# Weight loads of the first experts in another order around the last stores of a hybrid attention and MoE step

**Profiler page.** One profiled execution on the slowest core, in us unless ns is written; L12 is line 12 of the kernel. 1 busy time (PEld: TensorE's weight loads), 2 busy tenths in 40 slices (PEclk: granted clock), 3 DMA queues, 4 the chain that ended last, 5 costly groups with the idle time before them and its releaser, 6 DMA issues.

```text
span 724.5 us, 11934 instructions
## 1 busy us (share of the span) xinstructions
PE 701.2 (97%) x3839; PEld 552.4 (76%) x3839; DVE 560.9 (77%) x877; ACT 451.8 (62%) x708; POOL 148.7 (21%) x154
## 2 busy tenths in 40 slices
PE   7899999999999999999998999999999999999994
PEld 4677887887778778788887888888888888888841
DVE  5865866866858885373785999999999999999757
ACT  7555354453465642221334988889888888898745
POOL 1110010110110111000013243333333333331114
PEclk9999999999999999999999999999999999999998
DMA  9992930330311637514346999999999999998758
GB/s 351 269 304 71 204 87 0 87 87 0 87 59 66 236 110 273 199 59 138 124 165 241 416 410 404 400 387 376 405 384 395 377 394 396 368 401 333 269 201 337
DMA packets 79642, 178.78 MB, mean 247 GB/s; under 512 B 41184, under 2 KB 45224, under 8 KB 71416
## 3 DMA queue, kind: packets, MB, share of 16 engines
q1 hardware_dynamic: 70104, 160.79, 60.8%
q0 software_dynamic: 9216, 16.93, 6.2%
q10 hardware_dynamic: 288, 0.62, 0.3%
HBM read 159.58 MB, written 35.37 MB: 269 GB/s over the span
## 4 chain that ended last, share of the span: by engine, by line
PE 56%; issue 32%; DVE 4%; DMA 3%; POOL 2%; ACT 1%; POOLq 0%; SPq 0%; DVEq 0%
PE psZ L1225 24%; PE psS L1252 12%; PE psZ L1006 11%; PE psT L768 4%; PE psOG L1078 1%; DMA yy<-y_d 1%; DMA wi_raw<-w_in 1%; PE psOG L768 1%; POOL st L2453 1%; PE psT L1063 1%; DVE x1a L2426 1%; DVE wo_lo L1905 1%; DMA xg<-h_d,idx_src 1%; PE psZ L1243 0%; POOL st L2452 0%
## 5 line engine op out<-in xcount | busy, mean ns | idle before, releaser
L2158 DVE TENSOR_TENSOR wg_lo<-wg,wg_hi 128x1024 fp32r<-128x1024 f32 x128 | 150.6, 1218 | 3.1 <-ACT wg_hi L1361 2.9
L1361 ACT ACTIVATE wg_hi<-wg 128x1024 fp32r<-128x1024 f32 x128 | 128.8, 1061 | 4.5 <-PE psZ L1225 2.6
L1225 PE MATMUL psZ<-wg_hi,xg_hi 128*128 128x512 f32 x256 | 103.0, 402 | 0.6 <-ACT xg_hi L1361 0.6
L1225 PE MATMUL psZ<-wg_hi,xg_lo 128*128 128x512 f32 x256 | 100.6, 393 | 0.0
L1225 PE MATMUL psZ<-wg_lo,xg_hi 128*128 128x512 f32 x256 | 100.5, 393 | 0.0
L832 PE MATMUL psZ<-wi_hi,xT_hi 128*128 128x512 f32 (+1 forms) x256 | 96.6, 377 | 2.6 <-DVE wi_lo L1758 2.6
L832 PE MATMUL psZ<-wi_lo,xT_hi 128*128 128x512 f32 (+1 forms) x256 | 93.6, 366 | 0.0
L832 PE MATMUL psZ<-wi_hi,xT_lo 128*128 128x512 f32 (+1 forms) x256 | 93.6, 366 | 0.0
L2497 POOL DMA_INDIRECT y_d<-y_t,idx_dst x32 | 50.9, 1590 | 187.7 <-ACT y_t L1361 187.7
L2312 DVE TENSOR_TENSOR wd_lo<-wd,wd_hi 128x2048 fp32r<-128x2048 f32 x31 | 71.1, 2293 | 21.3 <-ACT wd_hi L1361 21.3
L2493 POOL DMA_INDIRECT xg<-h_d,idx_src x32 | 57.6, 1800 | 23.8 <-issue 15.2
(11 more groups left out here) (320 smaller groups left out, 1320.9 us busy)
## 6 DMA issues: line engine op xcount, KB each, us to landing
wg<-w_gate SPq DMA_DIRECT2D x32, 1024.0 KB
wg<-w_up SPq DMA_DIRECT2D x32, 1024.0 KB
wd<-w_down SPq DMA_DIRECT2D x32, 1024.0 KB, 12.7
y_d<-wo_stage SPq DMA_DIRECT2D x1, 4608.0 KB
mix_d<-mix_t SPq DMA_DIRECT2D x9, 512.0 KB, 3.2
m_t<-mix_d SPq DMA_DIRECT2D x9, 512.0 KB, 3.7
h_d<-h_t SPq DMA_DIRECT2D x9, 512.0 KB, 3.5
wi_raw<-w_in SPq DMA_DIRECT2D x4, 1024.0 KB, 14.5
```

The costliest lines, as they stand in the source:

```text
L1225: last = nc.tensor.matmul(psZ[z][:], a[:, c, :], w, start=(n == 0), stop=(n == 3 * DC - 1))
L1361: return nc.scalar.activation(out, in_, ACT.Copy)
L2158: tt(wg_lo[k][:, :, c, :], wg[k][:, :, c, :], wg_hi[p][:].bitcast(F32), ALU.subtract).then_inc(s_wgl, 1)
```

**Starting point.**

| | us |
|---|---|
| median of 3 runs (725.05 to 726.25) | 725.64 |
| the profiled execution, its own time | 726.25 |
| span of the profiled execution | 724.5 |
| TensorE matmul busy (share of the span) | 701.2 (97%) |
| VectorE busy | 560.9 (77%) |
| ScalarE busy | 451.8 (62%) |
| GpSimd busy | 148.7 (21%) |

**Computes.**

```python
z = rmsnorm(x) @ w_in                        # q, k, v, u, v_g in one projection
x = x + concat([attention(q, k, v), gmlp(u, v_g)]) @ w_out
h = rmsnorm(x)
# router: best of 4 groups, then the best 2 of its 8 experts
for e in range(32):
    hid = silu(h @ w_gate[e]) * (h @ w_up[e])        # 1024 -> 256
    y = y + combine[:, e:e + 1] * (hid @ w_down[e])  # 256 -> 1024
return rmsnorm(x + y), ...                           # and new k, v, gMLP rows
```

**Change tried.** The load of expert 1's down weights no longer stands in stage 2, behind a wait for `s_u`; it now follows expert 1's gate and up weights after the last output projection, ahead of the last store of h. The load of expert 2's gate and up weights moves ahead of the wait for expert 0's gather. Everything else keeps its place.

```diff
                     load_expert(0)
-                    sp.wait_ge(s_u, T)
-                    load_down(0, 1, 1, s_wd[1])
                 elif t == 6:
                     sp.dma_start(rows(mix_d, T_P), mix_t[:]).then_inc(s_mix, 16)
...
             sp.wait_ge(s_op, 2 * T)
-            load_gate_up(0, 1, 1, s_wg[1])
+            load_expert(1)
             store_h(T_P)
+            load_gate_up(0, 2, 2, s_wg[2])
             sp.wait_ge(s_ga[0], 16)
-            load_gate_up(0, 2, 2, s_wg[2])
             load_down(0, 2, 2, s_wd[2])
             load_expert(3)
```

**Outcome.** Change in run time: +0.75%.

The changed kernel takes 729.98 us (median of 5 runs, 728.38 to 732.06) against 725.05 us for the kernel before beside it (724.74 to 726.25), 4.9 us more. Over all 16 executions of the changed kernel on record (728.38 to 733.12) the ratio is 1.0075, 95% interval 1.0055 to 1.0095: slower by about 5 us. The profiled execution took 731.23 us, with a span of 729.5 us, 5.0 us more than that of before.

A forecast was written before the change was run, and what follows sets the result against it. The prediction took TensorE to bound the kernel from the first expert on, with expert 0's gather on the path before it. Store +0.3 and gather +1.0 on 725.6 gave 726.9 us, range 725.6 to 728.6.

The forecast's parts named there:

- The place: The change was forecast to act between the end of the output projection and the first expert.
- earlier weights gain nothing: Expert stage and projection: TensorE is full there, so earlier weights and down weights taken out give nothing back.
- the last store of h, +0.3 us: Before the first gather: store lands near 383.3 in place of 380.8, about when the gather starts, costing 0 to 0.5 us.
- the gather beside a load, +1.0 us: Expert 0's gather shares DMA engines with expert 2's gate and up load until some 388.4: about 1 us more, not 6.
- the sum: Forecast total: +0.3 for the store, +1.0 for the gather, nothing back: 725.6 + 1.3 = 726.9 us.
- the slower case: First gather moves nothing until the load has drained, landing near 390.3 in place of 387.7: +2.6 us, 728.2 us.

**Why the prediction was wrong.**

**Forecast and outcome.** 726.9 us was forecast, 1.3 us more, just inside 0.2%; the kernel took 729.98 us against 725.05, a ratio of 1.0075 (1.0055 to 1.0095). The place was right; the cost there was not.

**The main cause.** The first gather of expert 0's rows is issued later and takes longer, and TensorE, which waits for it, then starts on a lower clock. From the projection's end to the first expert matmul it took 17.17 us before and 22.05 us after, 4.88 us more: 1.86 until the gather is issued, 1.63 in the gather, 1.39 behind it.

**Right: earlier weights gain nothing.** The experts' loop took 302.89 us before and 302.85 us after. Taking the down weights out of the projection gained nothing either: from the first store of h to the projection's end it took 110.05 us before (262.88 to 372.93) and 110.02 after (264.31 to 374.33).

**Wrong: the last store of h, +0.3 us.** It was argued that this store landed at about 380.8, when the DMA engines fell idle, and so could come 2.5 us later at almost no cost. The list of transfers gives its landing: 5.7 us after its issue, at 383.3, which is where the forecast put it only after the change. That left about 0.4 us until the tables released the gather. The mean share of the 16 engines had misled: it falls at 380.8, but not to nothing.

```profile
380.50:381.00 0.50, 0.00 (x0) 0.00 (x0) 0.47 (x2) 0.49 (x2) 0.00 (x0) 1.00 0.43 172
381.00:381.50 0.50, 0.00 (x0) 0.00 (x0) 0.47 (x2) 0.50 (x4) 0.00 (x0) 1.00 0.06 8
...
382.50:383.00 0.50, 0.50 (x8) 0.50 (x6) 0.30 (x2) 0.00 (x0) 0.00 (x0) 1.00 0.04 16
383.00:383.50 0.50, 0.50 (x7) 0.50 (x6) 0.47 (x5) 0.00 (x0) 0.00 (x0) 1.00 0.00 0
```

(windows of the kernel before; the last two columns are the DMA share and GB/s). A share of 0.06 is about one engine of 16. From 381 to 383 SyncE's queue still moved nine packets, 0.03 MB, the last near 382.7; nine is a sixteenth of the 144 packets that the store ahead of it, the only transfer of its stretch (366 to 371 us), took. So, it seems, the last sixteenth of the store went nearly 2 us behind the rest, and the store landed some 0.5 us after its last packet; why that part was late is not shown. The Trainium skill (DMA: Bandwidth & Descriptors, Anatomy of one DMA) says, of transfers issued from GpSimd, that the semaphore can't be raised until the last byte is confirmed in the target memory; this store, issued from SyncE, also landed behind its last packet and not with it.

So the store had no 2.5 us of slack. The 1 MB ahead of it made it land 2.2 us later, near the 2.5 us estimated, and 1.86 us of that was paid. With only the down weights moved, and nothing queued behind the store, the store took 7.90 us and the gather was issued 12.85 us after the projection's end (11.04 before, 12.90 with the whole change). With only the gate and up weights moved it was issued at 11.05 us.

**Undersized: the gather beside a load, +1.0 us.** It was 1.63 us more, of two kinds. One is the sharing that the sum meant. With only the gate and up weights moved, the gather was issued as early as before and its rows were there after 5.31 us in place of 3.72; the DMA engines were 1.01 busy as it was issued. With that load issued only once the store had landed, so that all of it lay beside the gather, the gather took 7.75 us and the kernel 734.33 us, a ratio of 1.0103. There the gather's first packets came only some 3.4 us after its instruction on GpSimd had ended (some 0.5 us in the kernel before), when four fifths of the load were through. That is close to the slower case that the prediction priced at +2.6 us, a gather that waits until the load has drained; in the changed kernel the load was all but through 1.4 us after the gather's instruction, and less was lost. The Trainium skill (DMA: Bandwidth & Descriptors, Issuing engines are not separate DMA queues) says that transfers from SyncE and from GpSimd run on the same 16 engines and interleave; the trace agrees for the load's end, where packets of both queues stand side by side.

The other kind was not in the sum: the late gather's own instruction took 1.96 us in place of 1.24, 0.72 more, which leaves 0.9 for the sharing. On idle engines, with only the down weights moved, it took 2.01 us. In both it began during VectorE's subtraction of the weights' high part and ended 1.10 us after it; the gather of the kernel before came ahead of that step. No run moved this step, so the cause is read from the traces and not tested.

**Missing: the clock.** The sum took TensorE's own work after the gather as fixed. TensorE had no work for 4.45 us, and the granted clock then stood at 0.52 and 0.63 of full speed over the next two stretches of 2 us; the transposes took 1.97 us in place of 1.09. With 18 more filler matmul calls in the changed kernel, store and gather stayed as late, the clock stayed at 1.00, and the 3.80 us from transposes to expert matmul went back to 2.41, its value before. The kernel then took 729.84 us, a ratio of 1.0039 (1.0020 to 1.0058) against 1.0075 (from 1.0055) without the fillers; the two were not measured side by side, so the gain in time is not settled. The Trainium skill (TensorE: Matmul & The Clock Gate, What's actually happening) calls 1.2 GHz the default that activity releases to 2.4 GHz; the trace shows the fall after the wait and full speed again from 396 on.

**How the parts add up.** Each moved load costs alone: in the traces the stretch from the projection's end to the first expert matmul was 21.45 us with the down weights alone, 4.28 more than before, and 19.68 us with gate and up alone, 2.51 more, against 4.88 more with both. The two don't add, as both lengthen the gather (by 0.83 and 1.59 us; 1.63 together) and with either TensorE loses its clock (1.64 and 0.91 us; 1.39 together). With the whole change and the clock held at 1.00 by more filler, the stretch was still 3.41 us longer than before, so the late gather costs by itself. In time the single loads were milder than these traces: ratios of 1.0027 and, in a second measurement, 1.0039 for the down weights, and 1.0021 (0.9997 to 1.0046) for gate and up. Their executions spread over some 4 to 6 us, and the traced ones were among the longer. What the shorter ones save stays open.

**What to carry to other kernels.**

Read the landing of a store that something waits for from the list of transfers, not from the moment the mean share of the DMA engines falls, and compare it with the next condition of the same wait: here the store had about 0.4 us of slack, and almost all that was put ahead of it counted. Hold loads that nobody needs yet back until a short transfer on the critical path has been through, as the kernel before did with its wait for the first gather. Where GpSimd issues such a transfer, see what VectorE does beside it. Where TensorE waits for it, price the clock after the wait too, and size its fillers to end just before the landing, since fillers that overrun cost in turn (1.5 us in one run here, where the clock had fallen earlier and made them late).

**What the runs showed of the hardware.**

One 512 KB store to DRAM behind 2 MB of loads kept a share of about 0.06 of the 16 DMA engines busy for nearly 2 us after the rest had fallen idle, and landed some 0.5 us after its last packet. A mean DMA share near zero is not yet a landing.

The clock fell after waits of very different length: after 4.45 us without work the transposes already ran slow (1.97 us); after 2.57 us they ran at full speed (1.09 us), and the fall came a little later, with 0.77 us for the first expert matmul in place of 0.48. In one trace it fell to 0.50 from 378 to 380 us with TensorE busy all along; why wasn't found.

The gather's instruction on GpSimd took 0.99 us with VectorE idle (1.24 for the first one, where it came ahead of the step named next), and longer when it began during VectorE's subtraction of weights (both inputs in SBUF). In the kernel before, 25 of the 32 gathers did so in the experts' loop, from 422 us on, and took 1.96 to 1.98 us, each ending about 0.9 us after VectorE's step. The first gather ended 1.10 us after it in all five traces where it began during that step, whether that made 1.84 or 2.23 us. Beside VectorE's steps with an input from PSUM it stayed at 0.99.
